# The opening of an eight-core diffusion-backbone step: feature-major tokens from kernel(), and a first feed-forward that takes three weight blocks token tile by token tile

### Which function is being tuned?

```python
def _swiglu(h, w_in, w_out):
    g, u = jnp.split(h @ w_in, 2, axis=-1)
    return (jax.nn.silu(g) * u) @ w_out

def _layer(x, mod, lw, gla_h0, ssd_h0, rows):
    sh1, sc1, g1, sh2, sc2, g2, sh3, sc3, g3 = jnp.split(mod, N_MOD, axis=-1)
    h = _rmsnorm(x, lw['norm_ffn1']) * (1 + sc1) + sh1
    x = x + 0.5 * g1 * _swiglu(h, lw['ffn1_w_in'], lw['ffn1_w_out'])
    h = _rmsnorm(x, lw['norm_mix']) * (1 + sc2) + sh2
    m, sg, ss = _mixer(h, lw, gla_h0, ssd_h0, rows)
    x = x + g2 * m
    h = _rmsnorm(x, lw['norm_ffn2']) * (1 + sc3) + sh3
    x = x + 0.5 * g3 * _swiglu(h, lw['ffn2_w_in'], lw['ffn2_w_out'])
    return x, sg, ss

    # mod_ctx = silu(c_ctx) @ w_mod + b_mod for prompt tokens,
    # mod_lat = silu(c) @ w_mod + b_mod for sample tokens; w_mod is 1024 x 9216
```

### Which lines change?

`kernel()` lays out x as three tiles of 128 partitions x (8 x 512), so the tokens land in `xT` directly, and lays out the small table `rt` by columns; the turns and their copies are gone. Tile 0 of x is loaded first; tile 1 is loaded once the fourth modulation block has landed, tile 2 once the first feed-forward block has. The first feed-forward takes three weight blocks token tile by token tile (18 units) where it took two (12 units); tiles 1 and 2 are normed within these units (their squares, sums, reciprocal root and apply stand among the feed-forward's own work). The modulation blocks begin behind the third weight block, so one moves on by each step: block 16 stands behind output block 3, and block 17 moves into the mixer. The second feed-forward keeps its order.

```diff
-        rtA = FA.take(128, F32)
-        rtB = FA.take(128, F32)
-        xst = [FA.take(1024, F32) for _ in range(NCH)]
+        FA.off = 40960
         rstd0 = [FA.take(512, F32) for _ in range(3)]
-        tmp0 = [FA.take(512, F32) for _ in range(5)]
+        tmp0 = [FA.take(512, F32) for _ in range(8)]
...
-        mod_after_in = lambda i, b: 4 + b if i == 0 else None
-        mod_after_out = lambda i, m: 15 + m if i == 0 and m < 3 else None
+        mod_after_in = lambda i, b: 2 + b if i == 0 and b > 1 else None
+        mod_after_out = lambda i, m: 13 + m if i == 0 and m < 4 else None
         rstd_of = lambda i, t: rstd0[t] if i == 0 else rstd[(3 * i + t) % 2]
-        tmp_of = lambda i, n: tmp0[n % 5] if i == 0 else tmp[n % 3]
-        ntmp = lambda i: 5 if i == 0 else 3
+        tmp_of = lambda i, n: tmp0[n % 8] if i == 0 else tmp[n % 3]
+        ntmp = lambda i: 8 if i == 0 else 3
         grp = lambda t: 0 if t == 0 else 1
 
-        FF_IN = [(b, jj, t) for t in range(3) for b in range(2) for jj in range(2)]
-        FF_IN += [(b, jj, t) for b in range(2, 11) for jj in range(2) for t in range(3)]
+        def ff_order(n):
+            return [(b, jj, t) for t in range(3) for b in range(n) for jj in range(2)] + \
+                [(b, jj, t) for b in range(n, 11) for jj in range(2) for t in range(3)]
+
+        FF_IN = {0: ff_order(3), 2: ff_order(2)}
...
+                if (i, t) == (0, 0):
+                    e.wait_ge(*at("dsk", "cstb"))
...
-                for b, jj, t in FF_IN:
+                for n, (b, jj, t) in enumerate(FF_IN[i]):
                     if jj == 0 and t == 0:
                         e.wait_ge(*slots.landed(("in", i, b)))
                     sv = slots.of(("in", i, b), 8, 512)
-                    if b == 0 and jj == 0:
+                    if b == 0 and jj == 0 and (i, t) != (0, 0):
                         e.wait_ge(*at("hT", i, t, 7))
                     for kind, c0 in (("g", jj * 128), ("u", 256 + jj * 128)):
                         bk = begin(kind, i, b, jj, t)
-                        acc(bk, [(sv[:, k, c0:c0 + 128], hT[:, k, t * 512:(t + 1) * 512]) for k in range(8)]) \
-                            .then_inc(*inc("f_" + kind, i, b, jj, t))
+                        for k in range(8):
+                            if (i, n, kind) == (0, 0, "g"):
+                                e.wait_ge(*at("hT", 0, 0, k))
+                            ins = e.matmul(bk, sv[:, k, c0:c0 + 128], hT[:, k, t * 512:(t + 1) * 512],
+                                           start=(k == 0), stop=(k == 7))
+                        ins.then_inc(*inc("f_" + kind, i, b, jj, t))
+                    if i == 0 and n in (2, 8):
+                        norm_sums(0, 1 if n == 2 else 2, sq8)
                     if (jj, t) == (1, 2) and mod_after_in(i, b):
                         mod_block(mod_after_in(i, b))
-                    if i == 2 and (b, jj, t) == FF_IN[3]:
+                    if i == 2 and n == 3:
...
-                    if mod_after_out(i, m):
-                        mod_block(mod_after_out(i, m))
                     e.wait_ge(*slots.landed(("out", i, m)))
                     for t in range(3):
                         if m == 0:
                             e.wait_ge(*at("actT", i, 10, 1, t))
                         out_tile(m, t)
+                    if mod_after_out(i, m):
+                        mod_block(mod_after_out(i, m))
...
-            e.wait_ge(*at("consts", 3))
-            bk = begin("rt")
-            e.transpose(bk[:, 0:120], rtA[0:120, :], identF[0:120, 0:120])
-            e.transpose(bk[:, 128:256], rtB, identF).then_inc(*inc("f_rt"))
-            def x_tile(t):
-                for c in range(4 * t, 4 * t + 4):
-                    if c % 4 == 0:
-                        e.wait_ge(*at("x%d" % t, c + 3))
-                    for half in range(2):
-                        bk = begin("x%d" % half, c)
-                        for kk in range(4):
-                            k = half * 4 + kk
-                            ins = e.transpose(bk[:, kk * 128:(kk + 1) * 128], xst[c][:, k * 128:(k + 1) * 128], identF)
-                        ins.then_inc(*inc("f_x%d" % half, c))
-
+            e.wait_ge(*at("consts"))
             e.wait_ge(*at("rows", 3))
             for n, (lo, hi) in enumerate(((0, 256), (256, 336))):
                 bk = begin("row", n)
                 e.matmul(bk[:, 0:hi - lo], onesF[0:1, :], rowtab[0:1, lo:hi], start=True, stop=True) \
                     .then_inc(*inc("f_row", n))
-            x_tile(0)
-            x_tile(1)
             norm_sums(0, 0, sq8)
             e.wait_ge(*at("scT"))
-            mod_block(0)
-            x_tile(2)
-            norm_sums(0, 1, sq8)
-            mod_block(1)
-            norm_sums(0, 2, sq8)
-            mod_block(2)
-            mod_block(3)
+            for hb in range(4):
+                mod_block(hb)
...
+                        if (M.w, h, s) == (0, 3, 0):
+                            mod_block(17, bank=3 + banks.next(5))
...
+                    if i == 0 and n in (1, 7):
+                        norm_squares(0, 1 if n == 1 else 2, sq8)
+                    if i == 0 and n in (3, 9):
+                        norm_rstd(0, 1 if n == 3 else 2)
+                        norm_apply(0, 1 if n == 3 else 2)
...
-            e.wait_ge(*at("cols"))
+            e.wait_ge(*at("rt", 1))
             e.activation(scT, cols[:, 72:88], AF.Silu).then_inc(*inc("scT"))
-
-            def x_tile(t):
-                for c in range(4 * t, 4 * t + 4):
-                    e.wait_ge(*at("f_x1", c))
-                    e.copy(xT[:, 4:8, c * 128:(c + 1) * 128],
-                           banks.of("x1", c).rearrange("p (k t) -> p k t", k=4)).then_inc(*inc("xT1", c))
-
-            x_tile(0)
             norm_squares(0, 0, sq8)
-            x_tile(1)
             norm_rstd(0, 0)
-            norm_squares(0, 1, sq8)
-            x_tile(2)
-            norm_rstd(0, 1)
-            norm_squares(0, 2, sq8)
-            norm_rstd(0, 2)
             e.wait_ge(*at("bcT", 1))
             e.activation(a_bc, a_bc, AF.Exp).then_inc(*inc("aexp"))
             e.wait_ge(*at("derived", 0))
-            for t in range(3):
-                norm_apply(0, t)
+            norm_apply(0, 0)
...
+                    if i == 0 and n in (2, 8):
+                        norm_scale(0, 1 if n == 2 else 2)
...
+                        if (w, h, s) == (0, 3, 3):
+                            mod_add(17)
+                            mod_derived(2, 15)
+                            mod_gate(2, 17)
...
-            x_tile(0)
-            x_tile(1)
-            mod_add(0)
-            x_tile(2)
+            norm_scale(0, 0)
             e.wait_ge(*at("aexp"))
             e.tensor_scalar(a_bc, a_bc, -1.0, None, ALU.mult).then_inc(*inc("a_bc"))
-            mod_add(1)
-            mod_add(2)
-            mod_add(3)
+            e.wait_ge(*at("rt", 1))
+            for hb in range(4):
+                mod_add(hb)
             mod_derived(0, 3)
...
+                        if w == 0:
+                            mod(17)
...
+            def x_tile(t):
+                for half in range(2):
+                    e.dma_start(out=xT[:, 4 * half:4 * half + 4, t * 512:(t + 1) * 512],
+                                in_=xin[t, :, 2048 * half:2048 * half + 2048].rearrange("p (k n) -> p k n", k=4)) \
+                        .then_inc(*dma("x%d" % t, half))
+
+            e.dma_start(out=cols, in_=rt[:, 0:240]).then_inc(*dma("rt", 0))
+            e.dma_start(out=snwT, in_=rt[:, 240:248]).then_inc(*dma("rt", 1))
+            x_tile(0)
+            e.dma_start(out=cst, in_=consts_d).then_inc(*dma("consts"))
             for n, (lo, src) in enumerate(((0, gnw), (256, dsk), (272, dtb), (304, alog))):
                 e.dma_start(out=rowtab[0:1, lo:lo + src.shape[1]], in_=src).then_inc(*dma("rows", n))
-            for c in range(NCH):
-                e.dma_start(out=xst[c], in_=xin[c * 128:(c + 1) * 128, :]).then_inc(*dma("x%d" % (c // 4), c))
+            e.wait_ge(*slots.landed(("mod", 3)))
+            x_tile(1)
+            e.wait_ge(*slots.landed(("in", 0, 0)))
+            x_tile(2)
...
-        m["xin"] = np.concatenate([xp[2 * i], xp[2 * i + 1], xs[i]], axis=0)
+        x = np.concatenate([xp[2 * i], xp[2 * i + 1], xs[i]], axis=0)
+        m["xin"] = np.ascontiguousarray(x.reshape(3, 512, 8, 128).transpose(0, 3, 2, 1)).reshape(3, 128, 8 * 512)
```

More of the change, by code:

```diff
@@ L139, in dout @@
         return nc.dram_tensor(name, list(shape), F32, kind="ExternalOutput").ap()
-    xin = din("xin", [TOK, D])
-    rt = din("rt", [240, 128])
+    xin = din("xin", [3, 128, 8 * 512])
+    rt = din("rt", [128, 248])
+    fnw = din("fnw", [1, D])
     consts_d = din("consts", [128, NCONST * 128])
@@ L158, in program @@
     dsk = din("d_skip", [1, 16])
-    snw = din("ssd_norm_w", [1, 1024])
     sg_in = din("sg", [2, 4, 128, 256])
@@ L527, in acc, with mod_block @@
                 return ins
```

(53 more changed lines are left out.)

### Where does the old version spend its time?

The page is one execution under the profiler, slowest core; times in us unless marked ns, Lnnn a source line. Parts: engine busy times, 40 slices in busy tenths (PEclk is TensorE's granted clock), DMA queues, the critical chain, the costliest instruction groups (busy, mean ns, idle before and its releaser), DMA issues.

```text
span 1543.4 us, 26311 instructions; the slowest of 8 cores (1529.2 to 1543.4 us)
## 1 busy us (share of the span) xinstructions
PE 1362.9 (88%) x9160; PEld 717.3 (46%) x9160; DVE 646.3 (42%) x1311; ACT 630.5 (41%) x1482; POOL 205.3 (13%) x202
## 2 busy tenths in 40 slices
PE   3699999999987788779787898799779999999997
PEld 3344444444434345544444445555554444444445
DVE  2421221111256737656666433863785321111124
ACT  2811111100366636634777616765657411110014
POOL 1101111111012212301211112102101000001000
PEclk9899999999999999989999999999999999999999
DMA  9929667779086593514333351210206443333523
GB/s 238 157 29 121 90 99 110 99 94 95 1 86 89 84 156 56 78 13 59 49 49 48 55 76 35 56 29 2 28 2 83 55 54 41 44 38 38 56 47 137
DMA packets 186853, 107.17 MB, mean 69 GB/s; under 512 B 77645, under 2 KB 183398, under 8 KB 186726
## 3 DMA queue, kind: packets, MB, share of 16 engines
q0 software_dynamic: 172320, 85.24, 44.7%
q1 hardware_dynamic: 14406, 20.25, 3.9%
HBM read 180.23 MB, written 10.49 MB: 124 GB/s over the span
## 4 chain that ended last, share of the span: by engine, by line
PE 69%; DVE 9%; ACT 8%; issue 8%; DMA 5%; DVEq 1%; SPq 0%; POOL 0%; ACTq 0%; POOLq 0%
PE PS L526 60%; DVE SB L1559 2%; DMA SB<-ffn_w_in 2%; ACT SB L1159 2%; PE PS L766 2%; DMA SB<-xin 2%; PE PS L858 1%; DVE SB L1598 1%; DVE SB L1570 1%; DMA SB<-w_mod 1%; PE PS L542 1%; ACT SB L1021 1%; DVE SB L1317 1%; PE PS L605 1%; ACT SB L1061 1%
## 5 line engine op out<-in xcount | busy, mean ns | idle before, releaser
L526 PE MATMUL PS<-SB 128*128 128x512 bf16 (+4 forms) x5882 | 1086.2, 343 | 55.8 <-DMA SB<-ffn_w_in 8.8
L526 PEld LDWEIGHTS PS<-SB 128*128 128x128 bf16 (+1 forms) x5882 | 507.7, 99 | 603.2 <-issue 91.0
L1330 DVE TENSOR_TENSOR SB<-SB,PS 128x512 bf16<-128x512 f32 x132 | 90.2, 687 | 367.7 <-PE PS L526 351.7
L1051 ACT ACTIVATE SB<-PS 128x512 f32<-128x512 f32 x132 | 78.2, 597 | 364.7 <-PE PS L526 364.7
L1323 DVE SCALAR_TENSOR_TENSOR SB<-PS,SB 128x512 f32<-128x512 f32 x95 | 71.0, 750 | 198.0 <-PE PS L526 197.8
L1159 ACT ACTIVATE SB<-PS,SB 128x128 f32<-128x128 f32 x384 | 108.0, 380 | 23.3 <-DVE SB L1598 14.8
L1756 POOL DMA_DIRECT2D SB<-ffn_w_in x44 | 38.7, 885 | 447.1 <-PE PS L526 441.3
L1598 DVE TENSOR_TENSOR SB<-SB 128x512 bf16<-128x512 f32 x96 | 66.8, 703 | 23.3 <-ACT SB L1159 23.3
L1021 ACT ACTIVATE SB<-SB 128x512 bf16<-128x512 f32 x72 | 39.4, 616 | 84.3 <-DVE SB L1323 84.3
L1756 POOL DMA_DIRECT2D SB<-w_in x52 | 46.2, 896 | 192.9 <-PE PS L526 192.9
L1783 POOL TENSOR_TENSOR SB<-SB 128x512 bf16<-128x512 bf16 x44 | 48.6, 1129 | 106.8 <-DVE SB L1535 62.1
(11 more groups left out here) (167 smaller groups left out, 1200.0 us busy)
## 6 DMA issues: line engine op xcount, KB each, us to landing
SB<-ffn_w_in POOLq DMA_DIRECT2D x44, 512.0 KB, 8.3
SB<-w_mod POOLq DMA_DIRECT2D x18, 1024.0 KB, 14.9
SB<-ffn_w_out POOLq DMA_DIRECT2D x16, 704.0 KB, 7.8
SB<-w_in POOLq DMA_DIRECT2D x16, 512.0 KB, 8.4
SB<-w_in POOLq DMA_DIRECT2D x8, 1024.0 KB, 9.7
SB<-w_out POOLq DMA_DIRECT2D x8, 1024.0 KB, 10.5
SB<-xin SPq DMA_DIRECT2D x12, 512.0 KB, 20.4
SB<-w_in POOLq DMA_DIRECT2D x24, 256.0 KB, 6.3
```

The costliest lines, as they stand in the source:

```text
L526: ins = e.matmul(out, lhsT, rhs, start=(i == 0), stop=(i == last))
L1051: e.activation(tmp[n % 3], banks.of("g", i, b, jj, t), AF.Silu).then_inc(*inc("sgt", i, b, jj, t))
L1330: e.tensor_tensor(actT[:, 2 * b + jj, t * 512:(t + 1) * 512], tmp[n % 3], banks.of("u", i, b, jj, t), ALU.mult).then_inc(*inc("actT", i, b ...
```

### What were the times without the change?

| | before |
|---|---|
| time, median of 3 runs | 1543.85 us (1542.64 to 1545.29) |
| the profiled execution's own time | 1544.98 us |
| its span, slowest core (core 4) | 1543.4 us |
| spans of the 8 cores | 1529.2 to 1543.4 us |
| PE busy | 1362.9 us (88%) |
| VectorE, ScalarE busy | 646.3 us (42%), 630.5 us (41%) |
| mean granted clock of the cores | 0.967 to 0.972 of full |
| PE busy in slices 1 and 2 of 40 (38.6 us each) | 3 and 6 tenths |

### Faster or slower?

New time over old: 1.0066, so slower.

The kernel after takes 1554.59 us (median of 5 runs, 1552.94 to 1557.27), where the kernel before, run beside it, takes 1543.85 us. The ratio is 1.0066 with a 95% interval of 1.005 to 1.0082: 10.7 us slower. The forecast was 1527.0 us. Times and ratios leave out runs in which one die ran at a lower granted clock than the other.

The account below looks back on a forecast made before the run. DMA traffic and the order of norms bound the opening, TensorE what follows. 119.6 - 99 = 20.6 us, less 1.8 us (two later modulation blocks) and 2 us (mixer block, output loads): about 17 us off, 1527 us, range 1517 to 1537.

Parts of the forecast that it names:

- the opening's step: Opening, first feed-forward: twelve units done by 99 us instead of 119.6 us, a gain of 20.6 us.
- the price of the block in the mixer: First mixer: 2 us charged for the one modulation block moved there and tighter output loads together.
- The strongest way to end slower: Reordered ring makes feed-forward wait for weights at several blocks, extra load stalls mixer: over 17 us, about 1549 us; slower 0.04.
- The rate: Opening's DMA: 4.1 MB by 20 us, 4.1 more by 35 us, the rest at 146 GB/s; first unit near 47 us.
- What lies beside the weights: Opening: second and third weight blocks, with tile 2 beside them, land by about 66 us, some 5 us of waiting inside.
- The wait for the third weight block: First feed-forward: the wait until 119.6 us goes, since four units now cover the next load.
- the forecast's baseline of 119.6 us: Kernel before, opening: twelve units and the wait for the third weight block end at 119.6 us.
- the 4 us charged for waits: First feed-forward: 4 us for waits of tiles 1 and 2, normed on ScalarE in a slack of three to five units.

### Why was the prediction wrong?

**The cause of the measured outcome.** The kernel after is slower because modulation block 17 was moved into the first mixer, to a place in TensorE's program that comes before its load can be there. TensorE waited 11.6 to 15.4 us for it on the eight cores (14.38 us on the slowest, where VectorE idled for 15.7 us at the same time), and the first mixer grew from 249.5 to 267.1 us. Two runs show it from both sides. With TensorE's use of the block moved to the end of the same head, and its load left where it was, the kernel took 0.9974 of the time before (0.9958 to 0.9989), where the whole change took 1.0066. With the kernel before and the block's move alone, the time was 1.0082 of before (1.0053 to 1.0112). The wait also cost clock: TensorE's granted clock over the first mixer, mean of the cores, was 0.927 before, 0.900 after the change and 0.902 with the block's move alone, and 0.930 with the block used late.

**The miss has two parts of about one size.** The forecast was 1527 us, the kernel took 1554.59 us. The opening gave 15.9 us less than forecast, and the first mixer cost 17.6 us where 2 us were charged for it and the output loads together. The mixer alone turned a gain into a loss. But without its wait the kernel still took 1538.1 us, 11 us over the forecast, so the opening's step failed in its own right.

**The step that failed first: the price of the block in the mixer.** The forecast took 2 us for the block's move together with tighter output loads, and said that nothing should eat the gain later. The block's matmuls are 1.0 us; the wait for its load was 13.4 us in the mean. The kernel's text and the diff had what was needed to see it. A load has two dates, and neither is that of its slot alone: when its issuing engine comes to it, in order, and when the consumer comes to it, in order. Here GpSimd issues it behind the gate weights of head 2, which wait 17.07 us for ScalarE and end at 511.2 us, and TensorE wants it at the start of head 3, at 508.2 us. The two dates are tied: the gate weights need a silu of the product that TensorE makes from 506.06 to 507.95 us, right before it asks for block 17. So the issue comes 3.0 us after TensorE's arrival, with the new opening and with the old one, and nothing covers the load's own 11 us.

**The strongest way to end slower** was put at about 1549 us, by weights waited for at several blocks of the feed-forward and by the extra load stalling the mixer. Its second half, the stall in the mixer, is what happened, as one wait, at 1554.59 us; the chance given for slower, 0.04, was far too low. The feed-forward from the thirteenth unit to its output projection took 197.1 us, 1.3 less than before (it holds nine modulation blocks where it held ten), so the first half did not occur there; a wait of 1.7 to 3.2 us for an output block came on four of the eight cores.

**The second step that failed: the opening's gain.** Forecast was 20.6 us at the end of the twelfth unit (99 us against 119.6; a unit is 16 matmuls of the feed-forward). Measured was 4.7 us at ScalarE's silu of the thirteenth unit (114.9 against 119.7, mean of the cores), and two modulation blocks of 0.8 to 1.0 us each had left this stretch. That the turns would go, that the first units would need tile 0 alone and that DMA would gate them was right. Four units were to be through by 66 us; on the slowest core they were through at about 84 us (the fourth starts at 80.59). The sizes were wrong in two terms:

- The rate. The sum kept the 274 GB/s of the stretch 20 to 40 us until 35 us. That rate belonged to float32 x rows in flight beside cast weights. After the change tile 0 and the constants had landed by 21 us and tile 1 waits, by the diff, for the fourth modulation block (42.8 us). So the cast loads were almost alone, and the same stretch moved 153 GB/s at a DMA share of 1.14; the kernel before moved 156 GB/s from 40 to 60 us, once its x was in. The Trainium skill, "DMA: Bandwidth & Descriptors", section "SWDGE vs HWDGE vs iDMA", gives casting to GpSimd's queue alone. The trace agrees in that all cast loads are in that queue. The first unit started at 53.56 us, not near 47.
- What lies beside the weights. The sum had the second and third blocks by 66 us with tile 2 beside them. They landed at 72.3 and 78.9 us: the second came 19.4 us behind the first, the third only 6.6 us behind the second, with x tiles 1 and 2 in flight until 71.7 us. The Trainium skill, "DMA: Bandwidth & Descriptors", section "Queues, rings and completion order", has each DMA engine go round robin over the queues that have work. The trace agrees in that x loads issued at 43 and 53 us slowed a weight block issued at 31 us. This was tested beside a kernel that differs only in the date of the x loads (both use block 17 late): with tile 1 held until the first weight block had landed and tile 2 until the third, the second block landed at 60.5 us, not 70.4, the thirteenth silu came 5.8 us earlier, and the ratio to before fell from 0.9974 to 0.9937 (0.9913 to 0.9961).

**The clock took part of it too.** After the 10.04 us of idle time before the third unit, that unit took 6.44 us on the slowest core. The granted clock was 0.50 in its first 3.22 us, the lower of the two levels, 1.2 GHz. With the x tiles loaded later the gap was 0.68 us, the granted clock 1.00, 2.4 GHz, and the unit took 3.61 us. So the idle time cost 2.8 us more in this one unit. The Trainium skill, "TensorE: Matmul & The Clock Gate", section "What's actually happening", has the lower level as that of an idle array. The unit behind the long gap agrees.

**What held.** The wait for the third weight block before the thirteenth unit (4.69 us on core 4 of the kernel before) went, as forecast; it is that of the slowest core, and on the eight cores it was 1.0 to 4.9 us, so the forecast's baseline of 119.6 us was on the high side. Norming tiles 1 and 2 within the feed-forward cost no wait that the kernel after shows, so the 4 us charged for waits were not spent; but the norm sums of the two tiles now stand between the units and take 1.89 us of TensorE each, for which the sum had no term. With tile 1 loaded later, 3.74 us of waiting for its squares appeared. From the start of the second mixer to the end all kernels take 841.5 to 843.0 us in the mean of their cores.

**What is known in part.** The output projection and the norms behind it took 2.6 us longer than before. Two modulation blocks more stand there (four, not two), and the cores without a wait take 125.6 us against 123.9; four cores also wait 1.7 to 3.2 us for an output block. Putting modulation block 16 ahead of output block 3 left waits of 0.9 to 1.7 us on three cores, and its ratio of 0.9975 cannot be told from 0.9974 without it; how much that order is worth stays open. With block 17 used late the first mixer is still 2.9 us over before: 1 us is the block's matmuls, 1.3 us TensorE's longer wait for VectorE, which adds the block there; the rest stays open.

### What carries over to other kernels?

When a load moves to another stage, set the date at which its issuing engine reaches it in order beside the date at which the consumer reaches it in order; a block of 1 us of work cost 13.4 us of waiting, though blocks 4 to 16, which come by the same ring, were waited for on none of the cores. Where the issue itself hangs on work that the consumer does just before, no earlier start of the stage helps. Here a later use took the wait away, and an earlier issue, ahead of the gate weights, was not tried. A stretch's GB/s is that of its mix: take a rate for the new mix from a stretch that has it, and count everything in flight beside the block that is waited for. A change with a large gain in one stage and a small piece of work moved elsewhere needs both timed apart: here the small piece decided the sign.

### What did the runs show of the hardware?

Cast loads alone moved 153 GB/s at a DMA share of 1.14, and with x rows beside them 274 GB/s at a share of 1.07: the GB/s rose by 79% while the engines were no busier. (These are two kernels, both from 20 to 40 us.) A weight block issued at 31 us landed at 70.4 us with x loads issued at 43 and 53 us by the other queue beside it, and at 60.5 us when those were issued at 50 and 71 us. A TensorE unit of 16 matmuls took 6.44 us behind a gap of 10.04 us, with a granted clock of 0.50 at its start, and 3.61 us behind a gap of 0.68 us, with a granted clock of 1.00. A wait of 11.6 to 15.4 us in the mixer was followed by eight matmuls of 128x512 in 2.75 to 3.59 us, which take 1.90 us without the wait.
